# One conv channel chunk at a time on VectorE, each tap waiting for the one before it

**Profile.** The page is one execution under the profiler, slowest core; times in us unless marked ns, Lnnn a source line. Parts: engine busy times, 40 slices in busy tenths (PEclk is TensorE's granted clock), DMA queues, the critical chain, the costliest instruction groups (busy, mean ns, idle before and its releaser), DMA issues.

```text
span 3456.9 us, 54474 instructions
## 1 busy us (share of the span) xinstructions
PE 3286.3 (95%) x21910; PEld 3041.9 (88%) x21910; DVE 2072.9 (60%) x3174; ACT 1516.0 (44%) x2095; POOL 29.1 (1%) x44
## 2 busy tenths in 40 slices
PE   7989998999999997999888999999999999999998
PEld 7878998999999997999778988888888888888886
DVE  4446977555545446675335478967676566666665
ACT  4444434444444334434224444454444444444444
POOL 0000000000000000000000000000000000000000
PEclk9989999999999998999889999999999999999999
DMA  9323543555555542434123466656666866666663
GB/s 282 125 96 138 186 163 134 177 182 182 182 182 182 194 171 83 173 126 155 61 85 135 160 206 207 210 201 228 221 215 230 310 244 243 242 240 241 240 219 139
DMA packets 108255, 638.72 MB, mean 185 GB/s; under 512 B 11616, under 2 KB 28160, under 8 KB 38960
## 3 DMA queue, kind: packets, MB, share of 16 engines
q1 hardware_dynamic: 100368, 591.44, 48.3%
q0 software_dynamic: 7472, 44.57, 3.6%
q10 hardware_dynamic: 240, 0.25, 0.0%
HBM read 597.42 MB, written 38.80 MB: 184 GB/s over the span
## 4 chain that ended last, share of the span: by engine, by line
PE 89%; DVE 6%; ACT 2%; issue 1%; DMA 1%; DVEq 0%; ACTq 0%; SPq 0%
PE bank L375 14%; PE bank L358 14%; PE bank L360 14%; PE bank L359 14%; PE bank L376 7%; PE bank L994 7%; PE bank L995 7%; PE bank L996 7%; DVE wlo L343 2%; PE bank L963 2%; PE bank L497 1%; ACT whi L337 1%; PE bank L494 1%; DMA raw<-stream 1%; PE bank L508 1%
## 5 line engine op out<-in xcount | busy, mean ns | idle before, releaser
L343 DVE TENSOR_TENSOR wlo<-raw,whi 128x1024 fp32r<-128x1024 f32 x1056 | 1288.6, 1225 | 1208.5 <-ACT whi L337 1205.5
L337 ACT CAST whi<-raw 128x1024 fp32r<-128x1024 f32 x1056 | 1104.5, 1048 | 1308.8 <-PE bank L360 783.8
L358 PE MATMUL bank<-xboth,whi 128*128 128x256 f32 x3312 | 948.9, 287 | 39.9 <-DVE xboth L1225 24.1
L359 PE MATMUL bank<-xboth,whi 128*128 128x256 f32 x3312 | 942.0, 284 | 0.0
L360 PE MATMUL bank<-xboth,wlo 128*128 128x256 f32 x3312 | 941.8, 284 | 0.0
L375 PE MATMUL bank<-xboth,whi 128*128 128x512 f32 x2048 | 727.0, 399 | 0.0
L358 PEld LDWEIGHTS bank<-xboth,whi 128*128 128x128 f32 x3312 | 641.6, 194 | 42.7 <-issue 39.7
L359 PEld LDWEIGHTS bank<-xboth,whi 128*128 128x128 f32 x3312 | 641.1, 194 | 0.7
L360 PEld LDWEIGHTS bank<-xboth,wlo 128*128 128x128 f32 x3312 | 640.7, 193 | 0.0
L376 PE MATMUL bank<-xboth,wlo 128*128 128x256 f32 x2048 | 573.1, 280 | 0.0
L375 PEld LDWEIGHTS bank<-xboth,whi 128*128 128x128 f32 x2048 | 384.7, 188 | 89.8
(11 more groups left out here) (348 smaller groups left out, 3030.8 us busy)
## 6 DMA issues: line engine op xcount, KB each, us to landing
raw<-stream SPq DMA_DIRECT2D x528, 1024.0 KB, 4.8
up_activations<-ust SPq DMA_DIRECT2D x128, 128.0 KB, 5.1
gate_matrix<-gstage POOLq DMA_DIRECT2D x8, 2048.0 KB, 14.0
gslice<-gate_matrix POOLq DMA_DIRECT2D x8, 2048.0 KB, 10.7
uin<-up_activations SPq DMA_DIRECT2D x32, 512.0 KB, 5.6
relative_band<-cband POOLq DMA_DIRECT2D x1, 3072.0 KB, 36.8
xraw<-xt SPq DMA_DIRECT2D x1, 2048.0 KB, 7.8
cbias<-relative_band POOLq DMA_DIRECT2D x1, 2048.0 KB, 20.8
```

What stands on the lines that cost most here:

```text
L337: nc.scalar.copy(whi[b.half][:, k, :], raw[b.raw][:, k, :]).then_inc(hi_done, 1)
L343: nc.vector.tensor_tensor(wlo[b.half][:, k, :], raw[b.raw][:, k, :], whi[b.half][:, k, :].bitcast(f32), ALU.subtract).then_inc(lo_done, 1)
L358: nc.tensor.matmul(o, whi[b.half][:, k, :], rhi[:, r, :], start=i == 0, stop=False)
L359: nc.tensor.matmul(o, whi[b.half][:, k, :], rlo[:, r, :], start=False, stop=False)
```

**Starting point.**

- median of three runs: 3458.67 us (3458.51 to 3460.42)
- the profiled execution, its time: 3458.67 us
- its span: 3456.9 us
- mean granted TensorE clock: 0.975 of full
- TensorE busy: 3286.3 us, 95%
- VectorE busy: 2072.9 us, 60%
- ScalarE busy: 1516.0 us, 44%

**Reference program.**

```python
def conformer_conv(d_in, conv_w, conv_b, ln_g, ln_b):
    val, gate = jnp.split(d_in, 2, axis=-1)
    glu = val * jax.nn.sigmoid(gate)
    y = lax.conv_general_dilated(glu, conv_w[:, None, :], window_strides=(1,),
                                 padding=[(CONV_K - 1, 0)], ...,
                                 feature_group_count=CONV_W) + conv_b
    return jax.nn.silu(layer_norm(y, ln_g, ln_b))
```

**Change tried.** The taps are issued one chunk at a time through `st.link`: eight taps of the same chunk per body (seven in the last of its four bodies), each waiting for the one directly before it. The semaphore `tapped` goes. The loop has the default unit of four blocks with 31 linked instructions per turn, so the first 24 bodies are a loop of six turns and the last 8 now a loop of two.

```diff
-            tapped = sem("tapped")
-            def taps(i, pair, g, n0):
-                for k in range(4 * i, min(4 * i + 4, CONV_K)):
-                    for m in range(2):
-                        c = pair + m
-                        w = vec[:, bass.ds(c * CONV_K + (VCOL["conv_w"] + k), 1)]
-                        acc, src = chunk(dacc, c), chunk(glu, c)
-                        if k == 0:
-                            nc.vector.tensor_scalar(acc, src[:, 0:T], w, vec[:, bass.ds(c + VCOL["conv_b"], 1)],
-                                                    ALU.mult, ALU.add).then_inc(tapped, 1)
-                        else:
-                            dve.wait_ge(tapped, g * (2 * CONV_K) + (n0 + 2 * k + m - 1))
-                            nc.vector.scalar_tensor_tensor(acc, src[:, k:k + T], w, acc, ALU.mult, ALU.add
-                                                           ).then_inc(tapped, 1)
+            def taps(i, c):
+                acc = chunk(dacc, c)
+                g = chunk(glu, c)
+                for k in range(8 * i, min(8 * i + 8, CONV_K)):
+                    w = vec[:, bass.ds(c * CONV_K + (VCOL["conv_w"] + k), 1)]
+                    if k == 0:
+                        st.link(nc.vector.tensor_scalar(acc, g[:, 0:T], w, vec[:, bass.ds(c + VCOL["conv_b"], 1)],
+                                                        ALU.mult, ALU.add))
+                    else:
+                        st.link(nc.vector.scalar_tensor_tensor(acc, g[:, k:k + T], w, acc, ALU.mult, ALU.add))
...
-                    taps(i % 8, g * 2 + base, g, base * CONV_K)
+                    taps(i % 4, g + base)
...
-            blocks(dve, st, FIRST["d_gate"], 24, conv_body(0, False), unit=8)
-            blocks(dve, st, FIRST["b_gate"], 8, conv_body(6, True), unit=8)
-            dve.wait_ge(tapped, WC * CONV_K)
+            blocks(dve, st, FIRST["d_gate"], 24, conv_body(0, False), per_turn=CONV_K)
+            blocks(dve, st, FIRST["b_gate"], 8, conv_body(6, True), per_turn=CONV_K)
```

**Predicted.** TensorE was taken to set the stage's pace, with VectorE having only 6% to spare. Eight turns, 238.3 us, with corrections 238.4, put `conv_done` +59.2 later; +0.6 cold start makes 59.8 on 3458.67: 3518.5 us, range 3506 to 3528.

**After the run.** New time over old: 1.0178, so slower.

The changed kernel takes 3520.47 us in the median (3518.56 to 3520.75), the kernel before 3459.11 us (3458.51 to 3460.42): a ratio of 1.0178, with a 95% interval of 1.0166 to 1.0192. The forecast was 3518.5 us, in a range of 3506 to 3528. The profiled execution after took 3519.47 us, with a span of 3517.7 us, 60.8 us over the span before.

A forecast was written before the change was run, and what follows sets the result against it.

The forecast's parts named there:

- VectorE becomes the bound in all 32 bodies: In the tap stage, VectorE needs 29.8 us a turn, 7.45 a body, against TensorE's 5.76, so VectorE sets the pace.
- A tap costs 0.665 us: In the changed loops, taps stand 0.665 us apart start to start, against 0.396 before, with wait and register work exposed.
- The end of a turn costs 0.92: At the end of each loop turn, the last tap's start to the next split takes 0.92 us.
- The delay is passed on in full: After `conv_done`, everything queued behind it starts later by the stage's whole delay, +59.2 us.
- The cold start costs 0.6 more: At norm_sum, TensorE idles some 16 us beforehand and loses 0 to 1.3 us more at 1.2 GHz, taken as +0.6.
- The first tap stays at 315.99: At the start of the tap stage, the first tap was taken to stay at 315.99 us, unmoved by the change.
- The wait is free: Rival for the taps: VectorE instructions never overlap, waited for or not, so the time stays 3458.7 us; chance 3%.
- Only the wait, not the register work: Rival for the looped taps: addresses are worked out ahead, a tap costs 0.52 us, +25 us, 3484; chance 7%.
- TensorE's clock falls: Rival for the tap stage: TensorE's stops lower its clock; staying at 1.2 GHz it would bound, +88 more, 3606; chance 4%.

The follow-up runs named there:

- chain_four: The changed kernel with the last four taps of each body left out, 16 of 31 taps per chunk computed; 3460.61 us, ratio 1.0000.
- chain_six: The changed kernel with the last two taps of each body left out, 24 of 31 taps per chunk computed; 3483.04 us, ratio 1.0063.
- chain_straight: The changed kernel with its 32 bodies written out as straight code, each tap still waiting for the one directly before it; 3484.49 us, ratio 1.0069.
- pairs_wait_last: The kernel before, chunks still interleaved and looped, but each tap waits for the one directly before it, not two places before; 3503.48 us, ratio 1.0124.

**Why the prediction was right, and where it missed.**

**VectorE becomes the bound in all 32 bodies: right.** A turn of four bodies was forecast at 29.8 us and takes 29.6 in the first loop (346.13 to 375.74), 7.40 a body against 7.45; the 7.48 above is a body with eight taps that doesn't end a turn. TensorE waits for `wlo` once a body, 1.4 us where 1.7 were forecast, and is busy 82% instead of 77%. A block that starts after a stop fills 6.02 us from its first matmul's start to its last one's end (362.30 to 368.32 in the first loop), where the forecast counted the pace of 5.76 us. What carried the forecast of the bound was the window's VectorE share of 94% ahead of the change, not the page's 60%; chain_four and chain_six show both sides of the limit of 5.76 us.

**A tap costs 0.665 us: nearly.** It is 0.653 in the loop of 24 bodies, where the register work is 80 ns, and 0.665 in the loop of 8, as in conv2. That is 0.012 x 156 taps = 1.9 us too much in the sum. The split into a link of 0.04 us and register work was right: chain_straight was forecast at 202 us and has 201.8.

**The end of a turn costs 0.92: too low.** It is 1.04 to 1.10 us in the loop of 24 bodies (1.10 from 345.03 to 346.13), some 0.7 us too little over its five turns' ends. The two misses have opposite signs and partly cancel, so the stage (238.4 forecast, 237.5 measured) is closer than its terms are. The rest of the terms stand within 0.2 us each.

**The delay is passed on in full: right.** From norm_sum to the end it is 2961.5 us against 2961.7.

**The cold start costs 0.6 more: not in this execution, but in most like it.** TensorE did idle 14.4 us ahead of norm_sum (forecast 16), against 5.3, but norm_sum took 5.18 us at a clock of 0.71, against 5.32 at 0.69. The six other cold starts measured here last 5.28, 5.31, 5.57, 5.96, 6.18 and 6.29 us. So a cold start costs 1.6 to 2.7 us over the warm 3.62. After 5.3 us of idle time it took 5.28 to 5.32 in all three kernels that have it; after 11.8 to 15.3 us it took 5.18 to 6.29, in the mean of five kernels 5.84, or 0.5 more than before. The forecast of 0.6 fits that mean; the changed kernel's one profiled execution is the exception, and among the five the length of the idle time does not order them.

**"The first tap stays at 315.99": missed.** It moved to 318.75 in the profiled execution. The code ahead of it is the same in both kernels, and a forecast against one execution's span carries this error of up to 3 us. Without it the forecast of the total, +59.8, would have stood against some +58 by this pair of traces; against the medians, +61.4, it is 1.6 us low, and against the +59.5 of the larger sets of executions 0.3 high. That it comes this close to either is partly luck, since 2 us of what was measured depend on which executions are taken.

**The rivals.** *The wait is free* is out: pairs_wait_last changes nothing but the wait and costs 42 us. The rule of the Trainium skill quoted in the prediction ("VectorE: DVE Perf Modes", section "The DRAIN you can't avoid") would have given 3458.7 us. The same section adds, and the prediction left out: "A next op that is not held starts earlier"; the 0.396 us between taps that wait on the one two places before agree with that addition and not with the bare rule. As for a semaphore that "costs nothing extra here", the measurement decides against it for these taps: with a wait on the one directly before they stand 0.52 us apart in straight code. *Only the wait, not the register work* is what chain_straight does (+23.2, forecast for this rival +25), but not what a loop does. *TensorE's clock falls* was nearly out: the gaps of some 1.4 us in each body of the first loop left it at 1.00. In the b_gate bodies, with gaps up to 1.9 us, it fell for two stretches (0.86 over that window, the final stop included), and that cost nothing, because TensorE had the slack: one of the gaps just shrank to 0.4 us.

**What to carry to other kernels.**

In this kernel a chain of dependent small instructions costs each one's full duration and the wait (0.52 us) plus, in a loop, all the register work between them (0.65); a second independent chain, interleaved, hides both (0.396). So look for a second chain before issuing one alone. Put a wait right ahead of the instruction that needs it and not behind the one it is for, and price an engine by the length of its body in the stage against the engine that feeds on it, not by its busy share over the span. Look for independent work ahead of a wait on a long chain: one block of matmuls moved there was worth 7.5 us in the kernel before, where a version that leaves out half of the taps (chain_four) was no faster.

**What was not expected of the hardware.**

The register work in front of a looped tap was 80 ns in the changed kernel's first loop and 93 ns in its second, in chain_six and in conv2, for the same instruction, and it shows in the taps' distance (0.653 and 0.665 us). The form of the address can't be the whole reason: chain_six forms its addresses in its first loop as the changed kernel does, has 93 ns, and differs in the step of the wait's value (24 instead of 31 a turn) and in the taps left out. No run settles what decides it. And the spread of 2.8 us in the arrival of identical code at the same point, of which the nine kernels show 1.3 us already at 110 us, is larger than several of the terms that a sum like this one argues about.
